# First head's buffers moved off the last latent outputs, rotary keys between normed chunks, pooling by block, three more norm outputs on GpSimd

**Trace summary.** One profiled execution on the slowest core, in us unless ns is written; L12 is line 12 of the kernel. 1 busy time (PEld: TensorE's weight loads), 2 busy tenths in 40 slices (PEclk: granted clock), 3 DMA queues, 4 the chain that ended last, 5 costly groups with the idle time before them and its releaser, 6 DMA issues.

```text
span 2034.7 us, 31418 instructions; the slowest of 8 cores (2023.3 to 2034.7 us)
## 1 busy us (share of the span) xinstructions
PE 1911.2 (94%) x11195; PEld 932.0 (46%) x11195; DVE 883.2 (43%) x1357; ACT 788.3 (39%) x1189; POOL 345.9 (17%) x398
## 2 busy tenths in 40 slices
PE   2999999999879999999999999988999889999997
PEld 1444444446434444444444444434555434444446
DVE  1222224678574222246421115755776574212157
ACT  1222113455775111135511114556777485111135
POOL 1111015600110110145000024510000000000244
PEclk9999999999999999999999999988999999999999
DMA  9977764740332846516242220526777741422202
GB/s 179 198 126 106 111 94 74 117 77 2 53 57 50 133 81 111 95 36 94 41 73 50 43 43 1 90 55 118 134 134 138 130 82 28 76 50 43 43 37 89
DMA packets 162549, 167.52 MB, mean 82 GB/s; under 512 B 126360, under 2 KB 128860, under 8 KB 162144
## 3 DMA queue, kind: packets, MB, share of 16 engines
q0 software_dynamic: 31280, 119.22, 36.1%
q1 hardware_dynamic: 131120, 46.30, 10.8%
HBM read 245.83 MB, written 8.26 MB: 125 GB/s over the span
## 4 chain that ended last, share of the span: by engine, by line
PE 79%; DVE 6%; ACT 5%; DMA 5%; issue 4%; SPq 0%; POOL 0%; DVEq 0%; ACTq 0%; POOLq 0%
PE ps L698 43%; PE ps L712 22%; DMA big<-w_ada 3%; ACT big L1493 2%; PE ps L866 1%; PE ps L1468 1%; PE ps L821 1%; PE ps L375 1%; DMA big<-big 1%; DMA big<-xT 1%; PE ps L852 1%; PE ps L518 1%; PE ps L1181 1%; PE ps L1392 1%; PE ps L1393 1%
## 5 line engine op out<-in xcount | busy, mean ns | idle before, releaser
L698 PE MATMUL ps<-big 128*128 128x512 bf16 x4224 | 918.4, 379 | 4.1 <-DMA big<-w 3.2
L698 PEld LDWEIGHTS ps<-big 128*128 128x128 bf16 x4224 | 411.9, 98 | 499.3 <-issue 8.7
L757 DVE TENSOR_TENSOR big<-ps,big 128x512 bf16<-128x512 f32 x264 | 182.6, 692 | 689.5 <-PE ps L698 663.3
L712 PE MATMUL ps<-big 128*128 128x512 bf16 (+1 forms) x2288 | 459.7, 363 | 0.0
L738 ACT ACTIVATE big<-ps 128x512 f32<-128x512 f32 x264 | 157.3, 597 | 678.4 <-PE ps L698 678.4
L712 PEld LDWEIGHTS ps<-big 128*128 128x128 bf16 x2288 | 222.9, 98 | 230.6
L627 DVE SCALAR_TENSOR_TENSOR big<-ps,big 128x512 f32<-128x512 f32 (+1 forms) x152 | 109.5, 721 | 250.2 <-PE ps L712 210.7
L682 POOL DMA_DIRECT2D big<-w x88 | 47.4, 545 | 834.3 <-PE ps L698 301.1
L558 DVE TENSOR_TENSOR big<-big 128x512 f32<-128x512 f32 (+1 forms) x164 | 152.8, 932 | 25.8 <-ACT big L538 9.1
L1542 DVE TENSOR_REDUCE big<-ps 128x1 f32<-128x1536 f32 x64 | 112.4, 1756 | 55.4 <-PE ps L1393 53.4
L492 POOL TENSOR_TENSOR big<-big 128x512 f32<-128x512 f32 (+1 forms) x78 | 103.1, 1321 | 179.6 <-DVE big L627 179.3
(11 more groups left out here) (138 smaller groups left out, 1387.7 us busy)
## 6 DMA issues: line engine op xcount, KB each, us to landing
big<-w POOLq DMA_DIRECT2D x88, 512.0 KB, 7.7
big<-w_ada POOLq DMA_DIRECT2D x72, 512.0 KB, 9.9
big<-w POOLq DMA_DIRECT2D x32, 704.0 KB, 6.7
big<-xT SPq DMA_DIRECT2D x6, 1024.0 KB, 16.7
yT<-big SPq DMA_DIRECT2D x16, 256.0 KB, 2.0
big<-cp_w_in POOLq DMA_DIRECT2D x6, 512.0 KB, 13.9
big<-cp_w_out POOLq DMA_DIRECT2D x4, 512.0 KB, 18.3
big<-w_o POOLq DMA_DIRECT2D x4, 512.0 KB, 11.8
```

Source lines behind the costliest of these rows:

```text
L698: o = e.matmul(self.ps[b[m]], lhsT=self.WJ[j % NSLOT][:, m, k, :], rhs=self.H[:, k, sl], start=k == 0, stop=k == KC - 1)
L712: o = e.matmul(self.ps[b][:, 0:w], lhsT=self.WC[c][:, j, :], rhs=self.G[:, min(tb, 2), j, t0:t0 + w], start=j == 0, stop=j == NJ - 1)
L757: e.tensor_tensor(out=self.G[:, tb, j, :], in0=self.ps[self.bank[('up', f, j, tb, 1)]], in1=self.TA[self.ta[('up', f, j, tb)]], op=ALU.mul ...
```

**Old kernel.**

| what | value |
|---|---|
| median of 3 runs | 2035.41 us (2035.13 to 2035.91) |
| profiled execution, its own time | 2036.28 us |
| its span on core 0, the slowest | 2034.7 us |
| spans of the 8 cores | 2023.3 to 2034.7 us |
| TensorE (PE) busy | 1911.2 us, 94% |
| VectorE (DVE) busy | 883.2 us, 43% |
| ScalarE (ACT) busy | 788.3 us, 39% |
| GpSimd (POOL) busy | 345.9 us, 17% |
| mean granted TensorE clock, core 0 | 0.987 |

**Computes.**

```python
def conv_pool_mixer(x, ...):
    proj = x @ w_in                       # u, gate, hp
    a = conv_module(u, gate, ...)         # 31 taps, layer norm, silu
    b = pool_module(hp, pool_w, pool_scale)  # four groups: (mean - h) @ pool_w[g] * scale
    return jnp.concatenate([a, b], -1) @ w_out

c_kv, k_rope = rms_norm(x @ w_dkv[:, :256]), x @ w_dkv[:, 256:]
q = rms_norm(x @ w_dq) @ w_uq             # 8 heads of 128 + 64 rotary
k_rope, q_rope = apply_rope_2d(...)       # keys and queries of the latent tokens
k_nope, v = c_kv @ w_ukv                  # c_kv and k_rope are outputs too
y = softmax((q_nope k_nope + q_rope k_rope) * scale) v @ w_o
x = layer_norm(ALPHA * x + gate * y)      # after every sublayer
h = modulate(x, shift, scale)             # input of the next one
```

**Change tried.**

- `VH`, `QT` and `QR` get other SBUF places: the first head's `VH[0]`, `QT[0]`, `QR[0]` and `QR[1]` lie over `QD` only, `VH[1]`, `QR[2]` and `QR[3]` over the latent buffers that are stored. ScalarE and VectorE make the first head's tensors before `latents_left`, with narrower waits; the one-hot rows are loaded earlier.
- The rotary keys of block 0 are made between the normed chunks of the block before, ahead of the query latents' norm.
- The pooling projections go block by block, not group by group.
- GpSimd makes H for the blocks (1, 1), (4, 0) and (4, 1) as well.

```diff
@@ -55,7 +55,7 @@
 
 
 
-POOL_INPUT = ((1, 0), (3, 2))
+POOL_INPUT = ((1, 0), (1, 1), (3, 2), (4, 0), (4, 1))
 
 
 def tokens(sub, tb):
@@ -221,9 +221,10 @@
         self.KRb = self.view(go + 17408, (2048,), BF16)
         self.KT = [self.view(go + 21504 + i * 4096, (2048,), BF16) for i in range(2)]
 
-        self.VH = [self.view(go + 29696 + i * 4224, (16, 132), BF16) for i in range(2)]
-        self.QT = [self.view(go + 38144 + i * 3072, (T,), BF16) for i in range(2)]
-        self.QR = [self.view(go + 44288 + i * 3072, (T,), BF16) for i in range(4)]
+        self.VH = [self.view(go + o, (16, 132), BF16) for o in (40064, 29696)]
+        self.QT = [self.view(go + 44288 + i * 3072, (T,), BF16) for i in range(2)]
+
+        self.QR = [self.view(go + o, (T,), BF16) for o in (50432, 53504, 33920, 36992)]
         self.PT = [self.view(o, (12, 128), BF16) for o in (wo + 9216, go + 56576, go + 59648)]
         self.PP = [self.view(o, (T,), BF16) for o in (xb_off, wo + 6 * 4096, go + 62720)]
         self.OS = self.view(stat_off, (12, 128), BF16)
@@ -272,7 +273,8 @@
         self.pt_in = [s('pt_in%d' % i) for i in range(3)]
         self.ot_in = [s('ot_in%d' % i) for i in range(3)]
         self.cckv_in, self.ckr_in = s('cckv_in'), s('ckr_in')
-        self.ockv_out, self.okr_out, self.y_out = s('ockv_out'), s('okr_out'), s('y_out')
+        self.okr_out, self.y_out = s('okr_out'), s('y_out')
+        self.ockv_out = [s('ockv_out%d' % tb) for tb in range(NTB)]
 
         self.filled = s('filled')
 
@@ -801,9 +803,11 @@
         e.wait_ge(*self.ln_norm.at(('conv', 2, 3)))
         for slot in (4, 5):
             self.pool_w13(e, 1, slot)
-        for slot in (7, 8, 9, 10):
-            e.wait_ge(*self.filled.at(('y', 1, 2 * (slot - 7) + 1, 2)))
-            self.pool_w13(e, 1, slot)
+        for c in range(KC):
+            self.pool_ln_input(e, 1, 1, c)
+            if c % 2:
+                e.wait_ge(*self.filled.at(('y', 1, c, 2)))
+                self.pool_w13(e, 1, 7 + c // 2)
 
     def pe_ug(self, e, i, tb):
         cols = slice(i % 2 * 128, i % 2 * 128 + 128)
@@ -883,8 +887,8 @@
             if i or tb:
                 self.pe_ln_stat(e, 'conv', tb if i else tb - 1, i - 1 if i else 3)
         e.wait_ge(*self.wj_in[6].at('mix'))
-        for gi in range(4):
-            for tb in range(NTB):
+        for tb in range(NTB):
+            for gi in range(4):
                 b, was = self.banks.take(('pw', gi, tb), self.pw_scaled, (gi, tb))
                 e.wait_ge(*was)
                 e.wait_ge(*self.dt_done.at(gi))
@@ -1118,7 +1122,7 @@
         for tb in range(NTB):
             sl = slice(tb * TB, (tb + 1) * TB)
             e.wait_ge(*self.ckvf_done.at((tb, 1)))
-            e.dma_start(out=self.dr['ockvT'][:, sl].rearrange("(c p) t -> p c t", p=128), in_=self.CKVf[:, :, sl]).then_inc(*self.ockv_out.up(tb, 16))
+            e.dma_start(out=self.dr['ockvT'][:, sl].rearrange("(c p) t -> p c t", p=128), in_=self.CKVf[:, :, sl]).then_inc(*self.ockv_out[tb].up(0, 16))
             e.wait_ge(*self.kr_raw.at(tb))
             e.dma_start(out=self.dr['okrT'][:, sl], in_=self.KRraw[0:64, sl]).then_inc(*self.okr_out.up(tb, 16))
 
@@ -1143,9 +1147,10 @@
     def pool_mla(self, e):
         for c in range(KC):
             self.pool_ln_input(e, 3, 2, c)
-        e.wait_ge(*self.krb_done.at(2))
+        e.wait_ge(*self.qn_done.at((2, 2)))
         for i in range(4):
             e.dma_start(out=self.QR[i][64:68, 0:1024], in_=self.dr['onehot']).then_inc(*self.onehot_in[i].up(0, 16))
+        e.wait_ge(*self.krb_done.at(2))
         for pair in range(4):
             e.dma_start(out=self.WM[7 + pair], in_=self.dr['w_o'][pair]).then_inc(*self.wj_in[7 + pair].up('w_o', 16))
 
@@ -1153,9 +1158,12 @@
         e.wait_ge(*self.ot_in[2].at(7))
         for slot in range(7):
             self.pool_w13(e, 3, slot)
-        for slot in (7, 8, 9, 10):
-            e.wait_ge(*self.filled.at(('y', 4, 2 * (slot - 7) + 1, 2)))
-            self.pool_w13(e, 3, slot)
+        for tb in range(2):
+            for c in range(KC):
+                self.pool_ln_input(e, 4, tb, c)
+                if tb and c % 2:
+                    e.wait_ge(*self.filled.at(('y', 4, c, 2)))
+                    self.pool_w13(e, 3, 7 + c // 2)
 
     def pe_mla_rms(self, e, tb, kind, c):
         n = 3 if kind == 'q' else 2
@@ -1239,11 +1247,29 @@
         e.wait_ge(*self.filled.at(('lat', tb, 'k', c)))
         e.tensor_copy(out=self.CKVf[:, c, tb * TB:(tb + 1) * TB], in_=self.ps[self.bank[('lat', tb, 'k', c)]]).then_inc(*self.ckv_raw.up((tb, c)))
 
+    def dve_kr(self, e, tb):
+
+        sl = slice(tb * TB, (tb + 1) * TB)
+        a1, a2 = self.TA[0][0:64, :], self.TA[1][0:64, :]
+        e.wait_ge(*self.kr_raw.at(tb))
+        if tb:
+            e.wait_ge(*self.krb_done.at(0))
+        else:
+            e.wait_ge(*self.roc_in.at(0))
+            e.wait_ge(*self.ros_in.at(0))
+        e.tensor_tensor(out=a1, in0=self.KRraw[0:64, sl], in1=self.ROC[0:64, sl], op=ALU.mult).then_inc(*self.kr_cos.up(tb))
+        e.wait_ge(*self.filled.at(('krs', tb)))
+        e.tensor_tensor(out=a2, in0=self.ps[self.bank[('krs', tb)]][0:64, :], in1=self.ROS[0:64, sl], op=ALU.mult).then_inc(*self.kr_sin.up(tb))
+        e.wait_ge(*self.kr_sin.at(tb))
+        e.tensor_tensor(out=self.KRb[0:64, sl], in0=a1, in1=a2, op=ALU.add).then_inc(*self.krb_done.up(tb))
+
     def dve_mla_latents(self, e):
         for n in range(9):
             self.dve_ln_part(e, 3, 2, n, self.LATENT)
             if n in (3, 4):
                 self.dve_ckv_raw(e, 0, n - 3)
+            if n == 6:
+                self.dve_kr(e, 0)
         for tb in range(NTB):
             sl = slice(tb * TB, (tb + 1) * TB)
             if tb:
@@ -1254,18 +1280,8 @@
                 e.scalar_tensor_tensor(out=self.QN[:, c, sl], in0=self.QD[tb][:, c, :], scalar=self.vcol(CO_QG + c), in1=self.RS[1],
                                        op0=ALU.mult, op1=ALU.mult).then_inc(*self.qn_done.up((tb, c)))
             e.wait_ge(*self.kr_raw.at(tb))
-            if tb < 2:
-                if tb == 0:
-                    e.wait_ge(*self.roc_in.at(0))
-                    e.wait_ge(*self.ros_in.at(0))
-                a1, a2 = self.TA[0][0:64, :], self.TA[1][0:64, :]
-                if tb:
-                    e.wait_ge(*self.krb_done.at(0))
-                e.tensor_tensor(out=a1, in0=self.KRraw[0:64, sl], in1=self.ROC[0:64, sl], op=ALU.mult).then_inc(*self.kr_cos.up(tb))
-                e.wait_ge(*self.filled.at(('krs', tb)))
-                e.tensor_tensor(out=a2, in0=self.ps[self.bank[('krs', tb)]][0:64, :], in1=self.ROS[0:64, sl], op=ALU.mult).then_inc(*self.kr_sin.up(tb))
-                e.wait_ge(*self.kr_sin.at(tb))
-                e.tensor_tensor(out=self.KRb[0:64, sl], in0=a1, in1=a2, op=ALU.add).then_inc(*self.krb_done.up(tb))
+            if tb == 1:
+                self.dve_kr(e, tb)
             e.wait_ge(*self.rms_rstd.at((tb, 'k')))
             for c in range(2):
                 e.scalar_tensor_tensor(out=self.CKVf[:, c, sl], in0=self.CKVf[:, c, sl], scalar=self.vcol(CO_KVG + c), in1=self.RS[0],
@@ -1408,8 +1424,8 @@
             e.wait_ge(*self.v_done.at((h, 2 if h == 0 else 3)))
         if g and i % 2 == 0:
             e.wait_ge(*self.o_done.at((h, i // 2 - 1) if i else (h - 1, 5)))
-        if g == 0:
-            e.wait_ge(*self.vh_ones.at(0))
+        if i == 0 and h < 2:
+            e.wait_ge(*self.vh_ones.at(h))
         n_cols = 129 if i < 8 else 128
         for j in range(1 if i < 8 else 4):
             at = i % 2 * 132 if i < 8 else j * 128
@@ -1472,13 +1488,19 @@
     def latents_left(self, e):
 
         e.wait_ge(*self.krb_done.at(2))
-        e.wait_ge(*self.ockv_out.at(2))
+        for tb in range(NTB):
+            e.wait_ge(*self.ockv_out[tb].at(0))
         e.wait_ge(*self.okr_out.at(2))
 
     def act_attend(self, e):
-        self.latents_left(e)
+
+        e.wait_ge(*self.ckvb_done.at((1, 1)))
+        for tb in range(2):
+            e.wait_ge(*self.ockv_out[tb].at(0))
+        e.wait_ge(*self.qn_done.at((1, 2)))
         for kind, x in self.FIRST:
             self.act_ahead(e, kind, x, 0)
+        self.latents_left(e)
         for g in range(72):
             h, i = divmod(g, 9)
             for kind, x, nh in self.ahead(h, i):
@@ -1524,14 +1546,15 @@
                             in1=self.INVSUM[:, h % 2, 2 * p:2 * p + 2].unsqueeze(2).to_broadcast([128, 2, 128]), op=ALU.mult).then_inc(*self.o_done.up((h, p)))
 
     def dve_attend(self, e):
-        self.latents_left(e)
-        for i in range(2):
-            o = e.memset(self.VH[i][:, :, 128:129], 1.0)
-        o.then_inc(*self.vh_ones.up(0))
+        e.wait_ge(*self.qn_done.at((2, 2)))
+        e.wait_ge(*self.krb_done.at(2))
+        e.memset(self.VH[0][:, :, 128:129], 1.0).then_inc(*self.vh_ones.up(0))
         for kind, x in self.FIRST:
             self.dve_ahead(e, kind, x, 0)
             if kind == 'r' and x % 2:
```

(2 more changed lines are left out.)

**Forecast.** TensorE, busy 94% of the span, was taken as the bound, so time is saved only where it starves or runs slowly. Terms 11 + 1 + 4 + 1 = 17 us gave 2018.4 us, predicted as 2018, range 2011 to 2027.

**Outcome.** Change in run time: -0.62%.

| | before | after |
|---|---|---|
| median of all executions, first comparison | 2035.91 us | 2022.87 us |
| ratio, 95% interval | | 0.9938 (0.9919 to 0.9958), 8.6 to 16.5 us |
| median of all executions, compared again (E5) | 2028.67 us | 2018.59 us |
| ratio, 95% interval | | 0.9948 (0.9935 to 0.9961), 7.9 to 13.2 us |
| profiled span, slowest core | 2034.7 us | 2019.8 us |

Executions in which one die was held at a lower clock are in the medians and left out of the ratios. The busy time after is understated: its profile has records of 10997 matmuls, that of before of 11195, though both kernels run the same number. The change is faster, by about 12.6 us in the first comparison and 10.5 us in the second.

The account below looks back on a forecast made before the run.

Parts of the forecast that it names:

- Start of attention: At the first head, ScalarE starting earlier and TensorE keeping its clock were to save 11 us together.
- ScalarE's earlier start: At the first head, ScalarE no longer waits for the last stores and starts about 5 us earlier.
- a clock that stays up: At attention's start, 19.68 busy us at clock 0.59 become about 11.6; of those 8 us, 6 were counted.
- Norm outputs: In three norm stages, relieving ScalarE of 0.80 us makes TensorE the pace, 2.2 us per chunk instead of 2.45; 4 us.
- VectorE's slowing: In the norm stages, VectorE runs slower beside GpSimd; an unsized deduction from the saving.
- Latents: The 5.17 us wait for the rotary product goes, but about 4.5 us reappears one matmul group later; saves 1 us.
- Pooling by block: In pooling, block 0 needs four scalings instead of ten, saving about two 0.6 us scalings; 1 us.

Follow-up runs that it names:

- E5: The whole change run once more against the kernel before, on the chip of that call: 2018.59 us against 2028.67, ratio 0.9948 (0.9935 to 0.9961).

**Why the prediction was right in its range, and where it was not.**

**Main cause.** The change made the kernel 12.6 us faster (ratio 0.9938, 0.9919 to 0.9958), and 10.5 us when it was compared again. Two parts of about equal size carry it. The first head starts without waiting for the latents' stores: from its first product to the first score every core takes 11.05 us, where cores of before took 14.15 to 16.93, and no core falls to half clock there. And GpSimd makes three blocks of norm outputs, which takes 2.45 us per chunk down to 2.28. The whole change took 9.6 us off the mean over the cores; without the buffer moves it took 5.8 off, without the norm outputs 5.6. So they are worth 3.7 and 3.9 us in the finished kernel (standard error about 0.6 us each), and about 2 us are left for the rest.

**Start of attention: right mechanism, size too large.** The prediction gave 11 us: 5 for ScalarE's earlier start and 6 for a clock that stays up. ScalarE did start 5.3 us earlier, 1.72 us behind TensorE's first product instead of 7.04, but TensorE had waited for it for only 2.86 to 2.92 us, and that wait is what the earlier start can take away: it brought 3.1 us. With the buffers where they were, and TensorE kept busy through the wait by repeating one product, first product to first score stayed at 14.1 to 14.4 us, against 11.05. The 6 us of clock were read from core 0, the slowest, whose clock was 0.59 for 24.1 us. On that core the two together came out as forecast: first product to fourth score block took 32.6 us before and 21.2 after, 11.4 us less. The mean over the eight cores fell by 6.5 us. Core 1 of the same execution had nearly the same wait and lost nothing (TensorE's timeline, then a window with the clock behind the busy times):

```profile
1363.61 0.81 PE L1329 MATMUL ps<-big 128*128 128x512 bf16 x3 [2.86 <-ACT big L1336]
```

```profile
1371.00:1391.00 20.00, 17.01 (x116) 8.67 (x115) 12.92 (x11) 12.89 (x15) 0.00 (x0) 1.00 0.77 134
```

Only three of eight cores of before lost the clock in the first score blocks, at 15.65 - 10.12 = 5.5 us each. Over all profiles with the wait it was 6 of 32 cores, over those without it, or with it filled, 1 of 48. Between the first product and the first score some half clock stood on 23 of the 32 and on none of the 48, and cost 1 to 3 us. So two steps failed: one priced ScalarE's lead where TensorE's wait was the limit, and one took the slowest core's loss for what every core and every execution would give back. In the profile before the loss was frequent: from first score to the next FFN its cores averaged 297.6 us, and 294.8 in a kernel that differs from it only ahead of attention (rotary keys and pooling), with the wait in place. So the comparison with that profile can show more than the part is worth.

The page "TensorE: Matmul & The Clock Gate" of the Trainium skill, section "What's actually happening", says that a monitor sets the rate by how busy TensorE has been lately. The windows here agree: between 1336.7 and 1340 us, behind the wait of 5.17 us, the clock of before was 0.50, and 1.00 from 1343.4 to 1363.8 us, where TensorE was busy for 20.28 of 20.40 us.

**Norm outputs: right in size, 4 us forecast and 3.9 measured, with another engine as the pace.** The forecast had TensorE as the new pace at 2.2 us per chunk, 6 us over 24 chunks, and took 2 us off for VectorE's slowing and the like without a row for it; that the rest met the measurement is in part luck. The pace is VectorE, in the mixer and in both blocks of the attention output: its three operations (0.69, 0.74 and 0.91 us, with records that overlap a little) follow each other without a gap at 2.28 us. The subtraction took 0.68 us before the change and takes 0.91 where it overlaps GpSimd's output. 2.45 - 2.28 = 0.17 us over 24 chunks is 4.1 us.

The page "SBUF — State Buffer" of the Trainium skill, section "SBUF: two separate sides", says that a VectorE operation with two SBUF inputs and a GpSimd operation that reads SBUF exclude each other on a shared port. By that rule the subtraction, which reads two SBUF tiles, can be held up, and the residual update, which reads PSUM and one SBUF tile, cannot. The trace agrees in that: both overlap GpSimd's operation after the change, and it is 0.68 to 0.91 us for the one, 0.75 and 0.74 us for the other before and after.

**Latents: right, 1 us forecast, 0.7 measured.** The wait for the rotary product (5.17 us) went, and a new one stands behind VectorE's queue, 3.59 us where about 4.5 were forecast. Smaller waits behind it eat part of the difference: TensorE's waits in the stage, on core 0, sum to 7.9 us instead of 8.7, with a mean clock of 0.93 both times, and the stage went from 52.3 to 51.6 us.

**Pooling by block: wrong, 1 us forecast, none measured.** The prediction took the scaled outputs for what releases the first mixer output. TensorE sends all twelve projections first, through five banks that ScalarE's scalings free one by one, so the order of the twelve does not matter: from the first projection to the first output it is 9.36 us before, 9.34 after, and 9.31 to 9.37 with only this and the rotary order changed. ScalarE's twelve scalings took 7.04 us either way. The timelines of before and after show them in one row each:

```profile
512.66 7.04 ACT L979 ACTIVATE big<-ps,big 128x512 bf16<-128x512 f32 x12
```

```profile
515.18 7.04 ACT L983 ACTIVATE big<-ps,big 128x512 bf16<-128x512 f32 x12
```

**The total.** 17 us were forecast, 12.6 and 10.5 came: the range of 2011 to 2027 us held 2022.87. The excess is the start of attention, in both of its parts, and the pooling term.

**What stays open.** Changed alone, the three parts took 2.3, 2.5 and 1.1 us off the mean over the cores, 5.9 in sum against 9.6 for the whole. The runs that left one part out give 3.7 and 3.9 us, and so leave 2.0 us for the rest, which alone took 1.1 us off. But the ones with a part alone were on another chip and spread more from run to run, and the whole change averaged 2017.2 us over the cores in its first comparison and 2013.6 in the second. Against the chip speaks that the kernel before averaged 2023.1, 2023.2 and 2023.6 us on the three chips of these runs. Whether the parts reinforce each other through the clock, or the chips differ, isn't settled. One sign points to the rotary order: the six cores that fell to half clock in the first score blocks are all from the two kernels that have the old rotary order (6 of 16 cores), and none is from the two that have the wait with the new order (0 of 16). That would be a gain of the rotary order outside its own stage; no run changed it alone, and why it would act there is open. Nor is it settled why fewer cores fell to half clock about 210 us after the first score, near the end of the attention loop, after the change (one of eight in each of the two profiles) than before (five of eight).

**What to carry to other kernels.**

When a profile shows TensorE at half clock behind a wait, look at the same stretch on every core before pricing it: the wait's own length is there each time, the long clock loss only on some, so count it by its frequency. And price an earlier start by what the waiting engine waits, not by how much earlier the other one starts. Before reordering small matmuls, ask what the first consumer stands behind on TensorE itself; if all of them are sent ahead of it through the same few banks, their order is free. And when an operation moves from the pacing engine to an idle one, sum the operations of the third engine too, with what they take while both run.

**What the runs showed of the hardware that was not expected.**

- The same load costs very differently by where it falls. The four 512 KB pieces of w_o cost the attention loop 0 to 2.3 us at its start, and 10 to 13 us per core some 30 us later, when one transpose of the probabilities took 17.73 us. The page "DMA: Bandwidth & Descriptors" of the Trainium skill, section "Issuing engines are not separate DMA queues", says that DMAs of all issuing engines run on the same 16 DMA engines and interleave, which agrees with a transpose of SyncE being held up by loads of GpSimd.
- Waits of nearly equal length, 2.86 and 2.92 us, at the same place of the program left one core at full clock and took another to 0.59 for 24.1 us.
- Repeating a product into its own bank to fill a wait of 2.9 us kept the clock at 1.00 through the start of attention on all eight cores, though TensorE still waited 1.97 us before the first score. With the wait left as it was, 23 of 32 cores showed some half clock there.
